# Banded attention in a hybrid decoder layer: both key blocks' scores folded into one 128-column square before the softmax, values' differences, both groups of probabilities turned ahead of the scores

**Profiler page.** How to read it: one execution, slowest core, us unless ns; L and a number is a source line. 1 busy time by engine, 2 the same in 40 slices (tenths; PEclk the granted TensorE clock), 3 DMA queues, 4 the chain that set the end, 5 groups by cost and what they waited for, 6 DMA issues and landing times.

```text
span 1036.5 us, 12975 instructions
## 1 busy us (share of the span) xinstructions
PE 1017.6 (98%) x5011; PEld 817.7 (79%) x5011; DVE 699.0 (67%) x937; ACT 473.7 (46%) x787; POOL 93.2 (9%) x123
## 2 busy tenths in 40 slices
PE   6999999999999999999999999999999999999997
PEld 4577778867777888888888888888888888888885
DVE  4677678788885356996664564663659954478886
ACT  7320012387775105865455454456333334344343
POOL 0122100031332000000000000000331000101100
PEclk9999999999999999999999999999999999999999
DMA  9987634300002623147444444238996322545624
GB/s 334 296 236 256 230 124 143 82 1 2 1 2 87 198 82 142 61 126 260 150 160 147 161 155 142 102 122 304 359 387 228 108 96 83 204 180 173 212 103 162
DMA packets 94355, 165.80 MB, mean 160 GB/s; under 512 B 15547, under 2 KB 44636, under 8 KB 94172
## 3 DMA queue, kind: packets, MB, share of 16 engines
q1 hardware_dynamic: 82412, 122.48, 35.2%
q0 software_dynamic: 11888, 42.55, 11.4%
HBM read 127.23 MB, written 39.34 MB: 161 GB/s over the span
## 4 chain that ended last, share of the span: by engine, by line
PE 94%; DVE 2%; DMA 1%; ACT 1%; SPq 1%; issue 0%; DVEq 0%
PE bank L1241 29%; PE bank L1191 27%; PE bank L942 16%; PE bank L717 8%; PE bank L1202 3%; PE bank L842 2%; PE bank L973 2%; PE bank L984 1%; PE bank L1006 1%; DMA ada_chunk<-in_w_ada 1%; PE bank L1060 1%; PE bank L1071 1%; PE bank L796 1%; PE bank L1137 1%; PE bank L1051 0%; PE bank L1018 0%
## 5 line engine op out<-in xcount | busy, mean ns | idle before, releaser
L1241 PE MATMUL bank<-dn_hi,hid_hi 128*128 128x512 f32 x448 | 174.3, 389 | 0.0
L1241 PE MATMUL bank<-dn_lo,hid_hi 128*128 128x512 f32 x448 | 174.3, 389 | 0.0
L1241 PE MATMUL bank<-dn_hi,hid_lo 128*128 128x512 f32 x448 | 174.3, 389 | 0.0
L2350 ACT ACTIVATE hid_hi<-hid_raw 128x1024 fp32r<-128x1024 f32 x56 | 58.9, 1052 | 153.9 <-PE bank L1241 153.9
L1828 DVE TENSOR_TENSOR hid_lo<-hid_raw,hid_hi 128x1024 fp32r<-128x1024 f32 x56 | 68.3, 1220 | 84.7 <-ACT hid_hi L2350 84.7
L942 PE MATMUL bank<-w_hi,act_hi 128*128 128x512 f32 x248 | 98.4, 397 | 0.0
L1695 DVE TENSOR_TENSOR up_lo<-up_raw,up_hi 128x1024 fp32r<-128x1024 f32 x48 | 58.7, 1223 | 58.3 <-ACT up_hi L2243 58.2
L1241 PEld LDWEIGHTS bank<-dn_lo,hid_hi 128*128 128x128 f32 x448 | 84.1, 188 | 17.6
L1241 PEld LDWEIGHTS bank<-dn_hi,hid_lo 128*128 128x128 f32 x448 | 84.1, 188 | 17.5
L1241 PEld LDWEIGHTS bank<-dn_hi,hid_hi 128*128 128x128 f32 x448 | 84.1, 188 | 17.3
L942 PE MATMUL bank<-w_hi,act_lo 128*128 128x512 f32 x248 | 96.8, 390 | 0.0
(11 more groups left out here) (280 smaller groups left out, 1958.0 us busy)
## 6 DMA issues: line engine op xcount, KB each, us to landing
hidden_forms<-hid SPq DMA_DIRECT2D x56, 512.0 KB, 3.2
hid_raw<-hidden_forms SPq DMA_DIRECT2D x56, 512.0 KB, 3.8
ada_w<-in_w_ada POOLq DMA_DIRECT2D x32, 512.0 KB, 5.5
up_raw<-in_w_mlp_in SPq DMA_DIRECT2D x32, 512.0 KB, 5.2
dn_ring<-in_w_mlp_out POOLq DMA_DIRECT2D x24, 512.0 KB, 5.8
raw<-in_w_in SPq DMA_DIRECT2D x34, 256.0 KB, 4.4
ada_chunk<-in_w_ada SPq DMA_DIRECT2D x16, 512.0 KB, 9.4
dn_t<-in_w_mlp_out POOLq DMA_DIRECT2D x16, 512.0 KB, 7.8
```

Of the source, the lines that this page charges most:

```text
L1241: mm = pe.matmul(b, (hid_hi, hid_lo)[x][n % 2][:, k, t * P:(t + 1) * P], (dn_hi, dn_lo)[y][n % 2][:, k, :], start=(first and i == 0), stop ...
L2350: a.activation(hid_hi[n % 2][:, ks, :], hid_raw[n % 2][:, ks, :], ACT.Copy).then_inc(s_dhi, 1)
```

**Timings so far.**

- time, median of 3 runs (lowest to highest): 1038.65 us (1038.45 to 1039.17)
- the profiled execution: its own time / its span: 1038.28 us / 1036.5 us
- granted TensorE clock, mean share of full speed: 0.998
- TensorE busy: 1017.6 us (98%), 5011 matmuls
- VectorE busy: 699.0 us (67%), 937 instructions
- ScalarE busy: 473.7 us (46%), 787 instructions
- GpSimd busy: 93.2 us (9%), 123 instructions
- share of TensorE in the chain that ended last: 94%

**Task.**

```python
def sliding_window_attention(q, k, v, sinks, rel_bias):   # T=1024, 8 heads of 64, 2 kv heads, L=128
    ...
    i = np.arange(L)[:, None]
    j = np.arange(2 * L)[None, :]
    dist = i + L - j                                       # k2, v2: previous block, then own block
    band = (dist >= 0) & (dist < WINDOW)                   # WINDOW = 128
    valid = np.broadcast_to(band, (nb, L, 2 * L)).copy()
    valid[0] &= np.broadcast_to(j >= L, (L, 2 * L))
    bias = rel_bias.astype(jnp.float32)[t5_causal_bucket(dist)]
    ...
    s = jnp.einsum('bnqhgd,bnkhd->bhgnqk', qb, k2) * (dh ** -0.5) + bias
    s = jnp.where(valid, s, -jnp.inf)
    m = jnp.maximum(jnp.max(s, axis=-1, keepdims=True), sink)
    p = jnp.exp(s - m)
    p = p / (jnp.sum(p, axis=-1, keepdims=True) + jnp.exp(sink - m))
    o = jnp.einsum('bhgnqk,bnkhd->bnqhgd', p, v2)

# the layer: h = rms_norm(x)*(1+scale1)+shift1; proj = h @ w_in; attention as above, and beside it
# gated linear attention (4 heads, chunks of 64) with rms_norm and silu(g_out) on its output;
# x = x + gate1 * (concat(attn, gla) @ w_out); then an MLP with relu squared; a last rms_norm
```

**Change tried.** The scores of previous and own block are still computed as 256 columns. A copy under a mask then puts the own block's scores over the previous block's in PSUM, and scaling, bias, maxima, exponentials, normalising and transposes work on 128 columns. The turned square is copied once by ScalarE, and once more by VectorE multiplied with a mask of the own block. The output is square times previous values plus masked square times the difference of the two blocks' values (`v_step`). TensorE turns both groups of heads one behind the other, and the second round of scores stands behind `attend`; on VectorE `mix_gla` moves behind `normalise(n, 0)`.

```diff
--- before.py
+++ after.py
@@ -119,13 +119,13 @@
 def constants():
 
     onehot = np.zeros((BUCKETS + 1, 384), np.float32)
-    dist = 255 - np.arange(384)
-    valid = (dist >= 0) & (dist < P)
-    onehot[np.where(valid, bucket_of(dist), BUCKETS), np.arange(384)] = 1.0
+    place = np.arange(384)
+    onehot[np.where(place < 2 * P, bucket_of((2 * P - 1 - place) % P), BUCKETS), place] = 1.0
     j, i = np.arange(P)[:, None], np.arange(P)[None, :]
     tri = ((j <= i) & (j // CHUNK == i // CHUNK)).astype(np.float32)
     eye = np.eye(P, dtype=np.float32)
-    return {"identity": eye, "bucket_onehot": onehot, "chunk_causal": tri}
+    own_block = np.concatenate([i <= j, j <= i], axis=1).astype(np.float32)
+    return {"identity": eye, "bucket_onehot": onehot, "chunk_causal": tri, "own_block": own_block}
 
 
 class Chain:
...
@@ -231,7 +231,8 @@
     silu_g = at(130, "silu_g", [GLA_HEADS * DV])
     g_copy = at(132, "g_copy", [GLA_HEADS * DV])
     g_low = at(142, "g_low", [GLA_HEADS * DV])
-    prob = at(134, "prob", [HEADS, 2 * P])
+    prob = at(134, "prob", [HEADS, P])
+    v_step = at(138, "v_step", [NT, P])
     z_hi, z_lo = at(113, "z_hi", [T], F32R), at(117, "z_lo", [T], F32R)
     w_gate = at(125, "w_gate", [GLA_HEADS * DK])
     w_gate_hi, w_gate_lo = at(126, "w_gate_hi", [GLA_HEADS * DK], F32R), at(127, "w_gate_lo", [GLA_HEADS * DK], F32R)
@@ -250,6 +251,7 @@
 
     raw = at(162, "raw", [2, SLOT])
     prob_t = at(162, "prob_t", [2, 2, 4 * P])
+    own_q, own_k = at(129, "own_q", [P]), at(129.5, "own_k", [P])
     w_hi = at(178, "w_hi", [2, SLOT], F32R)
     w_lo = at(194, "w_lo", [2, SLOT], F32R)
 
@@ -276,12 +278,15 @@
     ssq, var, lnv, rstd, newt = vec(NT), vec(NT), vec(NT), vec(NT), vec(NT)
     ssq_first = vec(NT)
     col_sum = vec(4)
+    mark = vec(1)
     mx, nm, sd, es, rs, den = (vec(HEADS) for _ in range(6))
     gss, gvar, gln, grs, gnt = (vec(GLA_HEADS) for _ in range(5))
     decay3 = decay.rearrange("p (t c) -> p t c", t=2)
     cum_last3 = cum_last.rearrange("p (t c) -> p t c", t=2)
 
-    bank = [nc.alloc_psum_tensor(f"bank{i}", [P, 512], F32) for i in range(8)]
+    score_banks = nc.alloc_psum_tensor("score_banks", [P, 1024], F32)
+    bank = [score_banks[:, 0:512], score_banks[:, 512:1024]]
+    bank += [nc.alloc_psum_tensor(f"bank{i}", [P, 512], F32) for i in range(2, 8)]
 
     def sem(name):
         return nc.alloc_semaphore(name)
@@ -315,7 +320,7 @@
     s_sg_e, s_sg, s_sg_full = sem("silu_exp"), sem("silu_ready"), sem("g_out_full")
     s_sc_full, s_sc_free, s_nm, s_exp, s_pn = (
         sem(n) for n in ("scores_full", "scores_read", "neg_max", "exps", "probs_ready"))
-    s_pt_full, s_pt_2, s_pt_3 = sem("probs_t_full"), sem("probs_t_bank2_read"), sem("probs_t_bank3_read")
+    s_pt_full, s_pt, s_pt_own = sem("probs_t_full"), sem("probs_t_copied"), sem("probs_t_of_own_block")
     s_oa_full, s_oa_hi, s_oa_lo = sem("attn_out_full"), sem("attn_out_hi"), sem("attn_out_lo")
     s_at_full, s_at = sem("gla_a_full"), sem("gla_a_masked")
     s_ks_full, s_ks = sem("gla_ks_full"), sem("gla_ks_copied")
@@ -456,6 +461,8 @@
             ada_first(3)
             fill(1, 1, q_columns(0))
             sp.dma_start(tri[:, :], chunk_causal).then_inc(s_sink, 16)
+            sp.dma_start(own_q[:, :], own_block[:, 0:P]).then_inc(s_sink, 16)
+            sp.dma_start(own_k[:, :], own_block[:, P:2 * P]).then_inc(s_sink, 16)
             sp.dma_start(sinks, attn_sinks[0:1, :].broadcast_to([P, HEADS])).then_inc(s_sink, 16)
             with nc.allow_non_contiguous_dma(reason="256 gate biases, one a partition"):
                 sp.dma_start(b_gate_c, b_gate[0].rearrange("(t p) -> p t", p=P)).then_inc(s_sink, 16)
...
@@ -640,7 +648,6 @@
             pool.wait_ge(s_gate_v, 10)
             pool.memset(a_mask[:, :, :], 0.0).then_inc(s_zeros, 1)
             pool.memset(state_a[:, :, :], 0.0).then_inc(s_zeros, 1)
-            pool.memset(prob[:, :, 0:P], LOWEST).then_inc(s_zeros, 1)
 
             for n in range(NT):
                 pool.wait_ge(s_g_copy, n + 1)
@@ -962,27 +969,22 @@
             def probs_turned(n, g):
 
                 pe.wait_ge(s_pn, 2 * n + g + 1)
-                for kb in range(2):
-                    if g == 1:
-                        pe.wait_ge((s_pt_2, s_pt_3)[kb], 2 * n + 1)
-                    elif n > 0 and kb == 0:
-                        pe.wait_ge(s_oa_lo, n)
-                    elif kb == 1:
-                        pe.wait_ge(s_g_copy, n + 1)
-                    for h in range(4):
-                        mm = pe.transpose(bank[2 + kb][:, h * P:(h + 1) * P],
-                                          prob[:, 4 * g + h, kb * P:(kb + 1) * P], ident[:, :])
-                    mm.then_inc(s_pt_full, 1)
+                if g == 1:
+                    pe.wait_ge(s_g_copy, n + 1)
+                elif n > 0:
+                    pe.wait_ge(s_oa_lo, n)
+                for h in range(4):
+                    mm = pe.transpose(bank[2 + g][:, h * P:(h + 1) * P], prob[:, 4 * g + h, :], ident[:, :])
+                mm.then_inc(s_pt_full, 1)
 
             def attend(n):
 
+                pe.wait_ge(s_pt, 2 * n + 2)
+                pe.wait_ge(s_pt_own, 2 * n + 2)
                 for g in range(2):
-                    pe.wait_ge(s_pt_2, 2 * n + g + 1)
-                    pe.wait_ge(s_pt_3, 2 * n + g + 1)
-                for g in range(2):
-                    for kb in range(2):
-                        mm = pe.matmul(bank[2][g * DH:(g + 1) * DH, :], v_tok[:, n + kb, g * DH:(g + 1) * DH],
-                                       prob_t[:, :, kb, 2 * g * P:2 * (g + 1) * P], start=(kb == 0), stop=(kb == 1))
+                    for i, values in enumerate((v_tok, v_step)):
+                        mm = pe.matmul(bank[2][g * DH:(g + 1) * DH, :], values[:, n, g * DH:(g + 1) * DH],
+                                       prob_t[:, i, :, 2 * g * P:2 * (g + 1) * P], start=(i == 0), stop=(i == 1))
                 mm.then_inc(s_oa_full, 1)
 
             def out_turned(n):
@@ -995,7 +997,7 @@
             def front(n, r, first=False):
 
                 if not first or r > 0:
-                    pe.wait_ge(s_sc_free, 4 * n + 2 * r)
+                    pe.wait_ge(s_sc_free, 2 * n + r)
                 for j in range(2):
                     for g in range(HEADS // 4):
                         q = q_t[g * DH:(g + 1) * DH, 2 * r + j, tok(n)]
@@ -1035,7 +1037,8 @@
                 if n == 0:
                     pe.wait_ge(s_lo, SLOT_T + 3 + part)
                 elif part == 0:
-                    pe.wait_ge(s_pt_3, 2 * n)
+                    pe.wait_ge(s_pt, 2 * n)
+                    pe.wait_ge(s_pt_own, 2 * n)
                 wide_pass(SLOT_T + 2 + part, n, bank[3][:, :], part, s_sg_full if ks[-1] == 3 else None, ks)
 
             def gla_out_of(n):
@@ -1065,7 +1068,7 @@
                     elif n > 0:
                         pe.wait_ge(s_st_a, n)
                     else:
-                        pe.wait_ge(s_zeros, 3)
+                        pe.wait_ge(s_zeros, 2)
                     for h in range(GLA_HEADS):
                         r = slice((h % 2) * DK, (h % 2) * DK + DK)
                         mm = pe.matmul(out_cols(h, slice(ch * CHUNK, (ch + 1) * CHUNK)),
@@ -1089,11 +1092,11 @@
 
             for n in range(1, NT):
                 probs_turned(n - 1, 0)
+                probs_turned(n - 1, 1)
                 front(n, 0)
-                probs_turned(n - 1, 1)
                 gla_scores(n)
+                attend(n - 1)
                 front(n, 1)
-                attend(n - 1)
                 g_out(n, 0)
                 g_out(n, 1, range(0, 2))
                 out_turned(n - 1)
...
@@ -1488,7 +1491,9 @@
                 v.tensor_copy(v_tok[:, 1 + 4 * half:5 + 4 * half, :],
                               bank[2 + half][:, :].rearrange("p (t d) -> p t d", t=4))\
                     .then_inc(s_free, 1)
-            v.wait_ge(s_sink, 48)
+            v.wait_ge(s_free, G_V + 2)
+            v.tensor_tensor(v_step[:, :, :], v_tok[:, 1:NT + 1, :], v_tok[:, 0:NT, :], ALU.subtract)
+            v.wait_ge(s_sink, 80)
             for tt in range(2):
                 for half in range(2):
                     i = 2 * tt + half
...
@@ -1582,6 +1587,21 @@
                     ins = v.tensor_scalar(prob[:, i, :], prob[:, i, :], den[:, i:i + 1], None, ALU.mult)
                 ins.then_inc(s_pn, 1)
 
+
+            def scores_landed(n, g):
+
+                v.wait_ge(s_sc_full, 4 * n + 2 * g + 2)
+                if g == 0:
+                    v.memset(mark, 0.0)
+                else:
+                    gla_variance(n - 1)
+
+            def own_probs(n, g):
+
+                v.wait_ge(s_pt, 2 * n + g + 1)
+                v.tensor_tensor(prob_t[:, 1, g, :].rearrange("p (h q) -> p h q", h=4),
+                                bank[2 + g][:, :].rearrange("p (h q) -> p h q", h=4),
```

(48 more changed lines are left out.)

**Predicted.** TensorE was taken to bound the kernel where the change acts: 1038.65 - 8.1 (transposes) + 1.8 (waits) + 0.4 (last masked multiply) - 0.8 (maxima) + 0.2 (values' differences) = 1032.2 us, range 1030.0 to 1035.2.

**Outcome.** The edit hardly moved the run time (-0.34%).

| | before | after |
|---|---|---|
| time, median of 6 runs (lowest to highest) | 1038.57 us (1038.33 to 1039.17) | 1034.97 us (1034.54 to 1036.59) |
| the profiled execution: own time / span | 1038.28 / 1036.5 us | 1036.59 / 1034.5 us |
| TensorE busy, matmuls | 1017.6 us, 5011 | 1008.4 us, 4947 |
| VectorE busy, instructions | 699.0 us, 937 | 705.7 us, 959 |
| ScalarE busy | 473.7 us | 460.3 us |

The ratio after to before is 0.9966 with a 95% interval of 0.9956 to 0.9976: 3.6 us faster, where 6.4 us were forecast. TensorE has 64 matmuls less, eight a block, as the change says. The profiled execution of after was the longest of its six runs; five others took 1034.5 to 1035.6 us.

The account below looks back on a forecast made before the run.

Parts of the forecast that it names:

- TensorE bounds the loop, and eight transposes less shorten it by 1.03 us a block: Attention loop: eight of sixteen transposes of probabilities leave TensorE's chain, 1.03 us in each of seven blocks.
- What comes back: TensorE waits about 0.25 us a block for the gated output, 1.8 us in seven: Loop, ahead of the gated output's transposes: VectorE's path outlasts its cover; TensorE waits 0.25 us a block, 1.8 in seven.
- I estimate 4.5 us: VectorE's path from the second scores' end to the gated output: 4.5 us, against 4.31 us of the gate's projection.
- A wait of 0.25 us costs 0.25 us: Loop, at the gated output: the sum counts TensorE's wait at its own length, 1.8 us over seven blocks.
- The two masked multiplies a block fall under the scores: Loop, VectorE: two masked multiplies of turned probabilities a block are covered by the scores and add nothing to the sum.
- The loop as a whole: Seven attention blocks: transposes gain 7.2 us, waits for the gated output return 1.8 us, 5.4 us gained.
- Behind the loop, 0.87 us gained and 0.4 given back to the late second multiply: Last block: eight transposes less gain 0.87 us; the second masked multiply, behind the gated output, costs 0.4 us.
- Ahead of the loop 0.8 us gained on the maxima and 0.2 lost on the values' differences: VectorE's path to block 0: halved maxima give back 0.8 us; mostly hidden values' differences cost 0.2 us.
- Later stages keep their length: Stages after attention: the forecast sum has no term for them, so no change in time.
- Slower if the masked copy takes 2.4 us: Loop: PSUM-to-PSUM copy takes 2.4 us, not 0.7; TensorE waits 1.9 us a block, about 1044 us; slower by over 0.2%: 0.04.
- the price of the new order: Loop: values' products come ahead of the second scores, so only 4.31 us of gate's projection cover VectorE's path.

**Why the prediction was right in its direction and range, and 2.8 us off in its sum.**

The forecast was 1032.2 us (1030.0 to 1035.2); measured were 1034.97 us, from 1038.57. **The main cause of the outcome:** the change takes eight of sixteen transposes a block off TensorE, which bounded the attention loop, and with that makes VectorE's path from the first turned probabilities to the gated output the longer one. A block took 15.60 us before the change and takes 15.07 us after it. With the masked copy of scores left out (0.69 us, twice a block; the own block's scores are then missing from the result) the wait on that path vanished, a block took 14.39 us, and the kernel 1029.33 us. So 5.6 of the 9.2 us that this shorter kernel gains over the one before are given back. 1.2 of the 5.6 us come from one tiny operation of VectorE that GpSimd holds up: with GpSimd's multiply moved out of its way the kernel took 1033.77 us.

Point by point:

- *TensorE bounds the loop, and eight transposes less shorten it by 1.03 us a block.* Right, and not the whole gain. Without the masked copy the period fell by 1.21 us (15.60 to 14.39), though TensorE still waited some 0.15 us in it for the masked turned probabilities. What the transposes don't account for is a short wait for VectorE inside TensorE's own products, which the list of waits doesn't name. Before the change VectorE made the gated attention's second state (`state_b`) just in time: it was ready at 304.38 us, its first product started at 304.44, and the products with both states filled 0.96 us of the chain (lines below). Afterwards VectorE normalises half as many columns (0.88 us for four heads in place of 1.14), the state is ready before its products are due (240.25 against 240.47 us), and they fill 0.61 us. So 0.35 us a block left beside the 1.03, 1.38 together, against the 1.21 + 0.15 us measured. The traces show it; no run changed it alone.

```profile
303.78 0.60 DVE L1601 SCALAR_TENSOR_TENSOR state_b<-state_a,small,bank 128x128 f32<-128x128 f32 x2
...
304.44 0.32 PE L1071 MATMUL bank<-state_b,gq_t 64*64 64x128 f32 x1
```

- *What comes back: TensorE waits about 0.25 us a block for the gated output, 1.8 us in seven.* This is the term that was mis-sized. Its mechanism was right, down to the line that waits, but it measured 3.5 us of wait in seven blocks. The step that failed was "I estimate 4.5 us" for the path from the second scores' end to the gated output, to be covered by 4.31 us of the gate's projection. In the changed kernel 4.81 us pass from the second scores' end to the start of the gated output's transposes (231.76 to 236.57 us). The parts named were well sized: masked copy 0.69 us, scaling 0.69, maxima 0.69. (Added up from the lines of before, the path comes to 4.7 us: 5.26 us from 294.21 to 299.47 us, plus 0.7 for the copy, less 0.64 for a scaling and 0.61 for half the maxima. The 4.5 us is 0.2 lower without a reason given, and that did no harm: the first scaling began 0.48 us behind the scores before, and the masked copy begins 0.14 us behind them when nothing is stretched.) What was missing is an operation on four columns, the negation of the maxima of the first group, that took 1.14 us and not 0.16 because GpSimd's multiply for the gate (1.26 us) was under way. It ends when the multiply ends, and so the masked copy behind it starts late. With the multiply held until behind the variance the path measured 4.58 us (231.90 to 236.48 us), close to the estimate, the waits 2.2 us, and the kernel 1033.77 us.
- *A wait of 0.25 us costs 0.25 us.* The sum took this for granted, and it belongs to the same term. Before, the four transposes of the gated output began 0.16 us ahead of the end of the gate's last matmul (300.23 against 300.39 us) and filled 0.44 us of TensorE's chain; behind the wait they fill 0.66 us. So a wait of 0.51 us comes with 0.22 us more, and the period gives back 0.68 us (15.07 less 14.39), where 0.25 were forecast.
- *The two masked multiplies a block fall under the scores.* Nearly: TensorE waited for them 0.7 us in all, over the whole loop.
- *The loop as a whole:* a gain of 7.2 - 1.8 = 5.4 us was forecast. From the first transposes of the loop to the start of the last block's products for the state the trace shows 106.64 us before and 103.62 after, 3.0 us. That 2.4 us shortfall is nearly the whole error, and the multiply held behind the variance takes back 1.2 us of it (102.38 us). All of the 3.0 us come from the first six blocks. The last of the seven took 13.03 us before and 13.05 after, for TensorE waited in it 0.41 us for the gated output and then 0.33 us for ScalarE's copy of the gated attention's keys. With the masked copy left out it took 12.20 us.
- *Behind the loop, 0.87 us gained and 0.4 given back to the late second multiply.* Right: the stretch from there to the output projection's next product behind the last gated output went from 17.53 to 17.05 us, a gain of 0.48 us, with a wait of 0.29 us for the second masked multiply.
- *Ahead of the loop 0.8 us gained on the maxima and 0.2 lost on the values' differences.* Right in the sum: the first transposes of the loop began at 211.41 us before and 210.76 after, 0.65 us. TensorE waited 0.2 us for the operation behind the values' differences, as said.
- *Later stages keep their length.* Nearly. The three stretches sum to 4.1 us, and the spans of the fastest executions moved by just that (1036.5 to 1032.4 us). But 0.3 us more lie outside the span: an execution's own time is 1.8 us above its span before and 2.1 to 2.2 us after. That the prediction had not seen, and no run tells what it is, save that it is gone with the masked copy left out (1.8 us). The remaining 0.2 us between this and the median's gain of 3.6 us are the longer executions. In the longest, which is the one profiled, TensorE waited 0.9 us for a weights' slot of the output projection and 0.9 us near the end of the MLP's first product, neither of which the trace of before has. Asking for the residual rows later removed the first wait from its trace and left the time at 1035.17 us.
- *Slower if the masked copy takes 2.4 us.* It takes 0.69 us and this way was closed; PSUM as both source and target didn't slow it.

The order of work carries as much as the work removed: with the second scores put ahead of the values' products again, TensorE waited 1.4 us a block for VectorE to read the first scores, and the kernel took 1038.6 us, no faster than before. The prediction had seen the price of the new order (less cover for the path to the gated output) and not that the old one would have cost all of the gain.

The stretched operation could have been looked for in advance. The Trainium skill, in "SBUF — State Buffer", section "Who interferes with whom", states that a VectorE instruction with two inputs in SBUF contends with a GpSimd instruction that reads SBUF, and in the page's "Summary: rules for kernel authors" that the second one to issue is blocked until the first has finished. The traces agree: the blocked operation reads two small vectors in SBUF, was 0.98 us longer, and ended within 0.02 us of the multiply. In the kernel before, the same multiply ran beside the scaling of scores (one input in PSUM), and the same operation took 0.16 us in all 16 places. The change moved VectorE's work under GpSimd's, and no duration read from before could show that.

**What to carry to other kernels.**

When an engine that bounds a loop is relieved, the gain ends at the next longest path through the other engines: add up that path in the new order, and compare it with what covers it, before counting the gain. A few tenths of a microsecond missed in that sum come back once a block, and a wait can cost more than its length: beside one of 0.51 us the block lost 0.68 us here. Look inside the bounding engine's own pieces as well: sixteen products that took 0.96 us before took 0.61 us once the other engine was in time. Lay the new timeline of VectorE against GpSimd's too: a tiny operation with its operands in SBUF that comes to lie under a GpSimd one can take nearly as long as that one, 1.14 us beside 1.26 us in this kernel.

**What the runs showed of the hardware that was not expected.**

- A VectorE operation on 128x4 took 1.14 us instead of 0.16 (0.99 to 1.15 us, once in each of the seven blocks) beside a GpSimd multiply of 1.26 us whose operands lie in SBUF. A tensor-scalar operation on 128x4 with one tensor in SBUF was held the same way: 0.68 us for 0.17, ending 0.02 us after the multiply did. The masked copy and the scaling of 128x512, with an operand in PSUM, kept 0.69 us beside such a multiply.
- Delaying an engine that isn't on the path cost 2.3 us or gained 1.2 us, according to which tiny operation it then fell on (1037.25 and 1033.77 us against 1034.97).
- A masked copy from PSUM to PSUM of 128x512 took 0.69 us, the same as a scaling with bias from PSUM to SBUF.
